# Opening of a two-block layer program with the input first in the queue and the modulation in other PSUM banks, and paired query heads laid out over two key groups

## Chip, cores and metric

One core of a Trainium2 chip runs the whole program. The metric is device time in microseconds (us) of one execution. The kernel before ran three times: median 2925.52, lowest 2924.91, highest 2927.26.

## What is computed

256 latent tokens and 256 context tokens of width 1024 go through two layers of a first block; the latents then go through two layers of a second block, which the change does not touch. In float32:

```python
def layer(x, xc, mod_l, mod_c, ..., mixer, ctx_out):
    # nine modulation vectors per stream: mod = silu(c) @ ada_w + ada_b
    x  = ffn_step(x, sh1, sc1, g1, pre_wi, pre_wo)      # t + 0.5*g*swiglu(rms(t)*(1+sc)+sh)
    xc = ffn_step(xc, ch1, cc1, cg1, pre_wi, pre_wo)
    o_l, o_c = mixer(h_lat=modulate(rms(x), sh2, sc2), h_ctx=modulate(rms(xc), ch2, cc2))
    x = x + g2 * o_l
    x = ffn_step(x, sh3, sc3, g3, post_wi, post_wo)
```

The mixer of layer 1 is `window_gqa`: 16 query heads of width 64 in 4 key groups (head h uses keys and values h // 4), RMS norm with a gain and a rotation on queries and keys, scores against 256 latent keys (masked to a band of 128) and 256 context keys, a softmax with one more logit per head (the sink), the sum over values, then `@ w_o`.

## The kernel before, in words

Activations lie with the channel on the partition and the token in the free dimension. Every large product is made of three: weights and activations are each split in a rounded high part and a remainder, and high*high, high*low and low*high are summed in PSUM (L715 to L717 for dense units, L953 to L955 for the values). A **unit** is a 1 MB block of weights. Sync (SP) loads it into one of four raw buffers, once the unit four back is done (L687; for the first units, once a product of the modulation is done); ScalarE casts it to `w_hi` (L1276); VectorE writes the remainder over the raw buffer (L1820, `split`); TensorE multiplies. Units take the three PSUM pairs `ps0` to `ps2` in turn; a fourth pair, `pm`, holds sums. A planner (`plan_layer0`, `plan_layer1`) writes out the list of stages, and each engine walks that list in its own order.

**The opening.** The stages are `statistics`, `ada`, `norm` and the first FFN. SP's queue holds `vecs` (0.5 MB), the early constants, the first two of eight 1 MB blocks of `ada_w` (columns of the first two modulation vectors), then the input `xs` (2 MB, L689), then the other six blocks. Blocks from the fifth on wait for the product of the block four back (`ada_done`); so do the first FFN units, for blocks 5, 6 and 7. ScalarE squares the input (L1333), VectorE adds the squares (L1916), TensorE sums over partitions into `pm[:, 0]` (L751, `square_sums`), and ScalarE takes ln and exp (L1263, L1265, `rsqrt`). The modulation products use both halves of `pm` as their banks:

```python
    ADA_BANKS = [pm[:, 1, :], pm[:, 0, :]]
    ...
                pe.wait_ge(S["log_ready"], s.b["log_ready"])
```

so TensorE's `ada` waits until ScalarE has read the sum. Its ten steps are four `row` steps (one block, eight matmuls, L852) and a `turn` (16 small matmuls, L857) for each of the two vectors. ScalarE copies the rows out after each pair of row steps (L1300), VectorE adds the bias (L1872) and 1 to the scale (L1862), then splits FFN units 0 and 1, and then starts the norm: for each of eight chunks `scale` (L1936), then two ScalarE passes (`rounded`, L1355 and L1358), then `remainder` (L1944). The first half (`p == 0`) is the latents, the second the contexts. ScalarE casts units 0 and 1 at the end of its `ada`, ahead of the first pass. TensorE's `opening` takes chunk by chunk of unit 0 as the remainders come.

**Keys, values and pairs of layer 1.** The stage `gk` is one unit of keys, `gv` one unit of values, `pairs` the attention. The finishing of a `heads` unit is behind the unit itself: TensorE sums squares and rotates (`head_products`, L932 and L938), ScalarE takes ln and exp (`deviation`, L1263 and L1265), VectorE rotates and scales (`turned`, L2110 to L2124). For the last unit this falls to the stage behind it, here `gv`, whose `values` runs it after the whole unit. In `pairs` TensorE waits for `head_done` of the keys and for ScalarE's copy of the values (L1484). Two heads are worked on at a time, one in partitions 0 to 63 and one in 64 to 127, and both belong to the same key group; so the keys are needed in both halves, and TensorE first multiplies them with a permutation (`swap`, L1076) and VectorE copies that back (L2322). Only then come the scores of step 0 (L1087, and L1090 for the mask), their maximum (L2328), the probabilities (L1593), the scaling (L2360), the transposes (L1099) and the sums over values (L1110), 16 steps in all.

Of the kernel before, what the change touches and what calls it, by code (L numbers as in the profile page):

```python
# [25 lines left out]
P = 128  # L26
D = 1024
KC = D // P
SEQ = 256
# [15 lines left out]
HD = 64  # L45
# [50 lines left out]
for _name, _w in (("ones", P), ("fold", 2), ("eps", 1), ("ident", P), ("blocks", P), ("rot_axial", P), ("rot_part128", P), ("rot_part64", P),  # L96
                  ("swap", P), ("suffix", P), ("cos_axial", SEQ), ("sin_axial", SEQ), ("band", 2 * SEQ),
                  ("causal", 2 * SEQ), ("freq128", 1), ("freq64", 1)):
    CON[_name] = (_at, _w)
    _at += _w  # L100
# [4 lines left out]
def shape_constants():  # L105
# [24 lines left out]
    put("rot_part64", rotation(HD // 8, (HD, HD // 4)))  # L130
    put("swap", np.roll(np.eye(P), HD, axis=0))
    put("suffix", lane[:, None] >= lane[None, :])
# [54 lines left out]
def build(nc, x_t, vecs, consts, positions, cond_rows, ada_first, ada_t, pre_wi, pre_wo, post_wi, post_wo, a_w_qkv, a_w_o, b_w_qkv, b_w_o,  # L187
# [153 lines left out]
    def plan_layer0():  # L341
        statistics(BOTH, None)
        ada(range(0, 2))
        program.append(("begin", 0))
        norm(BOTH, None, mod=(0, 0))
        x = ffn(BOTH, pre_wi[0], pre_wo[0], (0, 2), fills=([(0, range(2, 4))], [(0, range(4, 5))], [(0, range(5, 8))], []))
        norm(BOTH, x, mod=(0, 1), before="heads")
        head_units(Run("dq", 4, KC, 2 * P, cols_of(a_w_qkv[0], 0, 2 * P), "dve"), BOTH, HD, "qk", 0, "rot_axial",
                   "cos_axial", "sin_axial", "a_q_gain")
        dk = head_units(Run("dk", 4, KC, 2 * P, cols_of(a_w_qkv[0], D, 2 * P), "dve"), BOTH, HD, "qk", KC, "rot_axial",  # L350
                        "cos_axial", "sin_axial", "a_k_gain")
        dv = value_units(Run("dv", 4, KC, 2 * P, cols_of(a_w_qkv[0], 2 * D, 2 * P), "act"), 4, "v")
        s = Stage("diff", waits=[("head_done", dk.b["head_done"] + 4), ("psum_read_act", dv.run.f0 + 4)])
        s.takes(scores_ready=2 * NI, score_max=NI, neg_max=NI, probs_ready=2 * NI, prob_sums=NI,
                prob2_scaled=NI, attn_ready=NI, attn_turned=NI, turned_copied=NI, out_head=A_HEADS, out_kept=A_HEADS,
                lam_step=4, lam_exp=1, out_squares=A_HEADS, out_sums=A_HEADS, out_log=A_HEADS, out_rstd=A_HEADS, out_full=A_HEADS, out_hi=A_HEADS, out_ready=A_HEADS)
        run = add(Run("dwo", 4, KC, 2 * P, cols_of(a_w_o[0], 0, 2 * P), "dve"))
        x = Stage("proj", run=run, N=BOTH, gate=(0, 5), x="h", ready=("out_ready", s.b["out_ready"]))
        norm(BOTH, x, mod=(0, 2))
        return ffn(BOTH, post_wi[0], post_wo[0], (0, 8),  # L360
                   fills=([(0, range(8, 9)), (1, range(0, 1))], [(1, range(1, 2))], [(1, range(2, 5))], []))

    def plan_layer1(x):
# [9 lines left out]
        n = B_Q_HEADS // 2 * 2  # L373
        s.takes(s_swap=2, s_swapped=2, s_tables=3, s_scores=n, s_max=n, s_neg=n, s_shift=n, s_probs=2 * n, s_sink=n, s_total=n,
                s_rcp=n, s_attn=2 * n, s_turned=2 * n, s_copied=2 * n, s_chunk=n // 2, s_hi=n // 2, s_out=n // 2)
# [142 lines left out]
    qk, v_lat = over("qk", 0, (2 * KC, BOTH)), over("v_lat", 32, (4, D))  # L518
    gq, gk, gv = over("gq", 0, (KC, SEQ)), over("gk", 8, (4, BOTH)), over("gv", 16, (4, B_KV_HEADS * HD))

# [50 lines left out]
    beside_bank = [ps[2][:, i, :].rearrange("p (m n) -> p m n", m=2) for i in range(2)]  # L571
    ADA_BANKS = [pm[:, 1, :], pm[:, 0, :]]

# [87 lines left out]
    with block:  # L661

        @block.sync
        def _(sp):
            sp.dma_start(vec_sb, vecs[:, :]).then_inc(vec_landed, 16)
            sp.dma_start(con_sb[:, 0:EARLY_CON], consts[:, 0:EARLY_CON]).then_inc(early_landed, 16)
            for kind, n in loads:
                if kind == "chunk":
# [17 lines left out]
                for c0, src in run.src(j):  # L686
                    sp.dma_start(dst[:, :, c0:c0 + src.shape[2]], src).then_inc(landing, 16)  # L687
                if (kind, n) == ("ada", 1):
                    sp.dma_start(xs, x_t.rearrange("(c p) n -> p c n", p=P)).then_inc(x_landed, 16)  # L689
                if (kind, n) == ("unit", 2):  # L690
# [8 lines left out]
        def _(pe):  # L699
# [160 lines left out]
            def ada(s):  # L860
                pe.wait_ge(cond_ready, 1)
                pe.wait_ge(early_landed, 16)
                pe.wait_ge(S["log_ready"], s.b["log_ready"])
                for k in range(len(s.steps)):
                    ada_step(s, k)

            def statistics(s):
                if s.after is not None:
                    return
                pe.wait_ge(early_landed, 16)  # L870
                square_sums(s, 0)

# [69 lines left out]
            def values(s):  # L942

                run = s.run
                for j in range(run.n):
                    u = Unit(run, j)
                    open_unit(u)
                    for i in range(s.tiles):
                        o = ps[u.slot][:, i // 2, (i % 2) * run.cols:(i % 2 + 1) * run.cols]
                        tok = slice(i * P, (i + 1) * P)  # L950
                        for k in range(KC):
                            hi, lo = weights(w_hi[u.slot], u, k, 0, run.cols), weights(w_lo[u.low], u, k, 0, run.cols)
                            pe.matmul(o, h_hi[:, k, tok], hi, start=k == 0, stop=False)  # L953
                            pe.matmul(o, h_hi[:, k, tok], lo, start=False, stop=False)  # L954
                            last = pe.matmul(o, h_lo[:, k, tok], hi, start=False, stop=k == KC - 1)  # L955
                    last.then_inc(unit_done, 1)
                    if s.tail and not j:
                        head_products(s.tail, s.tail.run.n - 1)
# [112 lines left out]
            def pairs(s):  # L1071
                b = s.b
                waits_of(pe, s)
                n = B_Q_HEADS // 2 * 2
                for c in range(2):
                    pe.matmul(bank[c], con("swap"), gk[:, c, :], start=True, stop=True).then_inc(S["s_swap"], 1)  # L1076
                pe.wait_ge(S["s_swapped"], b["s_swapped"] + 2)
                pe.wait_ge(S["s_tables"], b["s_tables"] + 3)
                sides = (slice(0, HD), slice(HD, P))

                def scores(i):
                    hp, q = divmod(i, 2)
                    kv = 2 * hp // B_GROUP
                    if i >= 2:
                        pe.wait_ge(S["s_probs"], b["s_probs"] + 2 * (i - 1))
                    for side, lanes in enumerate(sides):
                        pe.matmul(ps[i % 2][:, side, :], gq[lanes, hp, q * P:(q + 1) * P],  # L1087
                                  gk[lanes, kv // 2 + (0 if kv % 2 == side else 2), :], start=True, stop=False)
                    for side in range(2):
# [12 lines left out]
                def weigh(i):  # L1102
                    hp, q = divmod(i, 2)
                    kv = 2 * hp // B_GROUP
                    pe.wait_ge(S["s_copied"], b["s_copied"] + 2 * i + 2)
                    if q == 0 and hp >= 2:
                        pe.wait_ge(S["s_out"], b["s_out"] + hp - 1)
                    for k in range(4):
                        for side, lanes in enumerate(sides):
                            last = pe.matmul(pm[lanes, hp % 2, q * P:(q + 1) * P], gv[:, k, kv * HD:(kv + 1) * HD],  # L1110
                                             pair_t[:, 2 * (i % 2) + side, k * P:(k + 1) * P], start=k == 0, stop=k == 3)
# [133 lines left out]
            def branch_out(s):  # L1245
                waits_of(pe, s)
                sweep(pe, s.run, lambda u: dense(u, SEQ, x_of(s), s.ready))

            todo = dict(ada=ada, statistics=statistics, ffn_in=dense_run, proj=dense_run, heads=heads, values=values, diff=diff, soft=soft, pairs=pairs,
                        iw=iw, glu=dense_run, cc=cc, plain=plain, gates=gates, stick=stick,  # L1250
# [7 lines left out]
        def _(act):  # L1258
# [213 lines left out]
            def values(s):  # L1472
                run = s.run
                for j in range(run.n):
                    u = Unit(run, j)
                    split_ahead(u)
                    act.wait_ge(unit_done, u.count)
                    for i in range(s.tiles // 2):
# [6 lines left out]
                    last.then_inc(S[run.free], 1)  # L1485
                    if s.tail and not j:
                        deviation(s.tail, s.tail.run.n - 1)
# [324 lines left out]
        def _(dve):  # L1812
# [53 lines left out]
            def ada(s):  # L1866
                dve.wait_ge(vec_landed, 16)
                for i, which in enumerate(s.which):
# [8 lines left out]
                    adjust(one, which)  # L1877
                split(Unit(*units[0]))
                split(Unit(*units[1]))

# [66 lines left out]
            def norm(s):  # L1947
# [4 lines left out]
                for p in range(len(s.parts)):  # L1952
                    for c in range(KC + 2):
                        if c < KC:
                            scale(s, p, c)
                        if c >= 2:
                            remainder(s, p, c - 2)
# [355 lines left out]
            def pairs(s):  # L2313
                b, n = s.b, B_Q_HEADS // 2 * 2
                less_sink = stats[:, 32:32 + B_Q_HEADS]
                waits_of(dve, s)
                nc.vector.tensor_copy(ident_r, con("ident")).then_inc(S["s_tables"], 1)
                nc.vector.tensor_copy(band_r, con("band")).then_inc(S["s_tables"], 1)
                nc.vector.tensor_scalar(less_sink, vec("sink"), -1.0, None, ALU.mult).then_inc(S["s_tables"], 1)
                for c in range(2):  # L2320
                    dve.wait_ge(S["s_swap"], b["s_swap"] + c + 1)
                    nc.vector.tensor_copy(gk[:, 2 + c, :], bank[c]).then_inc(S["s_swapped"], 1)  # L2322
                dve.wait_ge(S["s_tables"], b["s_tables"] + 3)
# [418 lines left out]
def lay_out(inputs):  # L2742
# [18 lines left out]
    put("lambda", np.broadcast_to(arr["a_lambda"][0].reshape(1, -1), (P, 4 * HD)))  # L2761
    put("sink", np.broadcast_to(arr["b_sink"][0].reshape(1, -1), (P, B_Q_HEADS)))
    for l in range(DEPTH):
# [33 lines left out]
```

## Time and profile before

| what | value |
|---|---|
| the profiled execution's own time | 2923.73 us |
| its span | 2922.0 us |
| TensorE, share of the span busy | 96% |
| VectorE, ScalarE, GpSimd | 67%, 40%, 19% |
| mean granted clock of TensorE | 0.986 |
| median of three runs | 2925.52 us |

The span is the time from the first to the last instruction. Busy shares are means over the span; a row of a timeline reads start, duration, engine, line, and in brackets how long the engine had been idle and what it waited for.

### The profile page before, as it was taken

The numbers are of one execution on the slowest core, as the hardware profiler recorded it, in microseconds if no ns is written. First come the engines' busy times: TensorE is split into PE (matmuls) and PEld (weight loads), VectorE is DVE, ScalarE is ACT, GpSimd is POOL, SyncE is SP. The second block draws the span as 40 slices with busy tenths as digits, with TensorE's granted clock in tenths as the row PEclk, the third lists the DMA queues.
The fourth block names the chain that finished last, engine by engine and source line by source line (L and its number), as shares of the span: only waits on it lengthen the run. The fifth ranks groups of instructions, "written<-read, shape, count | busy, mean of one in ns | idle before, by whom it ended". The sixth has DMA issues, their size and how long they took to land.

```text
span 2922.0 us, 43506 instructions
## 1 busy us (share of the span) xinstructions
PE 2794.7 (96%) x18162; PEld 2512.6 (86%) x18162; DVE 1962.8 (67%) x2817; ACT 1176.9 (40%) x1564; POOL 542.0 (19%) x408
## 2 busy tenths in 40 slices
PE   5999999989999999999999999999989999999999
PEld 3888888857888888888877999998989999999999
DVE  3767854385767857557467755887666778867665
ACT  4222244375312133122456434445544444455443
POOL 0200100000100101001000100896000129930000
PEclk8999999999999999999999999999999999999999
DMA  7546532202546544354322575553456565535665
GB/s 255 180 150 201 178 98 87 87 1 73 155 155 202 177 134 152 120 161 152 116 81 59 141 199 153 165 174 118 150 166 179 163 181 155 161 110 180 161 183 140
DMA packets 593171, 427.37 MB, mean 146 GB/s; under 512 B 16848, under 2 KB 571088, under 8 KB 592720
## 3 DMA queue, kind: packets, MB, share of 16 engines
q1 hardware_dynamic: 592976, 424.59, 49.0%
q8 instruction: 144, 2.36, 0.3%
q14 instruction: 51, 0.42, 0.0%
HBM read 423.50 MB, written 1.05 MB: 145 GB/s over the span
## 4 chain that ended last, share of the span: by engine, by line
PE 82%; DVE 9%; ACT 5%; DMA 2%; issue 2%; SPq 0%; ACTq 0%; DVEq 0%
PE ps L715 22%; PE ps L717 22%; PE ps L716 22%; DVE w_lo L1820 4%; ACT w_hi L1276 3%; PE ps L953 1%; PE ps L955 1%; PE ps L954 1%; PE pm L932 1%; PE ps L791 1%; PE ps L829 1%; PE ps L830 1%; PE ps L831 1%; PE ps L792 1%; DMA raw<-in_w_in 1%
## 5 line engine op out<-in xcount | busy, mean ns | idle before, releaser
L715 PE MATMUL ps<-h_hi,w_hi 128*128 128x256 f32 (+1 forms) x3456 | 1106.6, 320 | 24.4 <-DVE w_lo L1820 15.8
L716 PE MATMUL ps<-h_lo,w_hi 128*128 128x256 f32 (+1 forms) x3456 | 1097.2, 317 | 0.0
L717 PE MATMUL ps<-h_hi,w_lo 128*128 128x256 f32 (+1 forms) x3456 | 1097.0, 317 | 0.0
L1820 DVE TENSOR_TENSOR w_lo<-raw,w_hi 128x2048 fp32r<-128x2048 f32 (+2 forms) x376 | 807.1, 2147 | 308.3 <-ACT w_hi L1276 304.9
L1276 ACT CAST w_hi<-raw 128x2048 fp32r<-128x2048 f32 (+2 forms) x376 | 631.1, 1679 | 439.2 <-PE ps L717 292.1
L715 PEld LDWEIGHTS ps<-h_hi,w_hi 128*128 128x128 f32 x3456 | 660.8, 191 | 73.9 <-DVE w_lo L1820 18.9
L716 PEld LDWEIGHTS ps<-h_lo,w_hi 128*128 128x128 f32 x3456 | 661.0, 191 | 43.8 <-issue 0.2
L717 PEld LDWEIGHTS ps<-h_hi,w_lo 128*128 128x128 f32 x3456 | 660.7, 191 | 43.0
L2644 POOL TENSOR_TENSOR act_lo<-sil,act_hi 128x512 fp32r<-128x512 f32 (+1 forms) x132 | 161.7, 1225 | 1716.8 <-DVE act_hi L2064 1326.3
L715 PE MATMUL ps<-act_hi,w_hi 128*128 128x256 f32 (+1 forms) x1122 | 367.7, 328 | 0.8 <-DVE w_lo L1820 0.7
L716 PE MATMUL ps<-act_lo,w_hi 128*128 128x256 f32 (+1 forms) x1122 | 366.5, 327 | 0.0
L717 PE MATMUL ps<-act_hi,w_lo 128*128 128x256 f32 (+1 forms) x1122 | 366.4, 327 | 0.0
L1892 DVE SCALAR_TENSOR_TENSOR dot_t<-chunk_w,cond_all 128x1024 f32<-128x1024 f32 x256 | 311.6, 1263 | 5.6 <-DMA chunk_w<-in_ada_t 5.6
L1426 ACT ACTIVATE sil<-ps 128x512 f32<-128x512 f32 (+1 forms) x88 | 47.9, 544 | 561.8 <-PE ps L717 558.3
L715 PEld LDWEIGHTS ps<-act_hi,w_hi 128*128 128x128 f32 x1122 | 213.3, 190 | 20.5 <-DVE w_lo L1820 1.8
L716 PEld LDWEIGHTS ps<-act_lo,w_hi 128*128 128x128 f32 x1122 | 213.4, 190 | 18.1
L717 PEld LDWEIGHTS ps<-act_hi,w_lo 128*128 128x128 f32 x1122 | 213.4, 190 | 18.0
L2671 POOL TENSOR_SCALAR cb_product<-cb_in,vec_sb 128x256 f32<-128x256 f32 x120 | 183.3, 1538 | 5.9
L1979 DVE SCALAR_TENSOR_TENSOR xs<-ps,mod_sb,xs 128x256 f32<-128x256 f32 x136 | 60.6, 480 | 159.8 <-PE ps L717 159.8
L2062 DVE TENSOR_TENSOR sil<-sil,ps 128x512 f32<-128x512 f32 (+1 forms) x88 | 54.5, 619 | 142.9 <-ACT sil L1426 142.8
L2677 POOL TENSOR_TENSOR cb_sum<-cb_sum,cb_product 128x512 f32<-128x512 f32 x60 | 102.6, 1709 | 5.0
L953 PE MATMUL ps<-w_hi,h_hi 128*128 128x256 f32 x288 | 82.2, 285 | 0.8 <-DVE rope_t L2110 0.8
(295 smaller groups left out, 3258.0 us busy)
## 6 DMA issues: line engine op xcount, KB each, us to landing
chunk_w<-in_ada_t SPq DMA_DIRECT2D x128, 512.0 KB, 3.5
raw<-in_w_in SPq DMA_DIRECT2D x62, 1024.0 KB, 5.3
raw<-in_ffn_pre_wi SPq DMA_DIRECT2D x88, 512.0 KB, 5.2
raw<-in_ffn_post_wi SPq DMA_DIRECT2D x88, 512.0 KB, 5.2
raw<-in_ffn_pre_wo SPq DMA_DIRECT2D x32, 704.0 KB, 4.6
raw<-in_ffn_post_wo SPq DMA_DIRECT2D x32, 704.0 KB, 4.7
raw<-in_w_ffn_gate SPq DMA_DIRECT2D x44, 512.0 KB, 4.0
raw<-in_w_ffn_up SPq DMA_DIRECT2D x44, 512.0 KB, 5.3
```

What stands on the lines that cost most here:

```text
L715: pe.matmul(o, hi, x_hi[:, k, tok], start=k == 0, stop=False)
L716: pe.matmul(o, hi, x_lo[:, k, tok], start=False, stop=False)
L717: return pe.matmul(o, weights(w_lo[u.low], u, k, m * P, P), x_hi[:, k, tok], start=False, stop=k == u.run.kc - 1)
L953: pe.matmul(o, h_hi[:, k, tok], hi, start=k == 0, stop=False)
L1276: nc.scalar.copy(w_hi[u.slot][:, 0:n], whole[:, 0:n]).then_inc(hi_ready, 1)
L1820: nc.vector.tensor_tensor(w_lo[u.low][:, 0:n], whole[:, 0:n], w_hi[u.slot][:, 0:n].bitcast(F32), ALU.subtract).then_inc(lo_ready, 1)
L1892: nc.vector.scalar_tensor_tensor(dot_t[st], chunk_w[n % 2], 1.0, cond_all[:, st, :], ALU.mult, ALU.mult, accum_out=mod_sb[s.layer][:, at_f ...
L1979: last = nc.vector.scalar_tensor_tensor(xs[:, c, tok], o, mod_sb[layer][:, which * KC + c, st:st + 1], xs[:, c, tok], ALU.mult, ALU.add)
L2062: nc.vector.tensor_tensor(sil[:, r, 0:N], sil[:, r, 0:N], ps[u.slot][:, 1, 0:N], ALU.mult).then_inc(S[run.free], 1)
L2644: nc.gpsimd.tensor_tensor(o, whole, hi.bitcast(F32), ALU.subtract).then_inc(S[signal], 1)
L2671: ins = nc.gpsimd.tensor_scalar((product if w else dst)[:, c, :], x, weights_of(c, w), None, ALU.mult)
L2677: nc.gpsimd.tensor_tensor(dst[:, chunks, :], dst[:, chunks, :], product[:, chunks, :], ALU.add).then_inc(S[signal], 1)
```

## The change

The input's transfer moves ahead of all blocks of `ada_w`. The banks of the modulation are those of `ps2`; TensorE's wait for the ln is gone; the sum of squares is multiplied after the third step of the modulation and no longer ahead of it. VectorE splits units 0 and 1 inside the norm's loop, behind the scaling of chunks 1 and 4. For a `values` stage with a single unit (only `gv`), the finishing of the keys is placed behind the first of its four token tiles on TensorE, and before the wait for the unit on ScalarE. The host permutes the query columns, the rows of `w_o` and the sinks so that a pair of heads has one head of each of two key groups; the swap and its copies go, and so do its constant, two of the four chunks of `gk`, and the wait of VectorE ahead of the tables of the mask.

```diff
-        statistics(BOTH, None)
-        ada(range(0, 2))
+        first = statistics(BOTH, None)
+        ada(range(0, 2)).first = first
...
-    ADA_BANKS = [pm[:, 1, :], pm[:, 0, :]]
+    ADA_BANKS = [bank[4], bank[5]]
...
             sp.dma_start(con_sb[:, 0:EARLY_CON], consts[:, 0:EARLY_CON]).then_inc(early_landed, 16)
+            sp.dma_start(xs, x_t.rearrange("(c p) n -> p c n", p=P)).then_inc(x_landed, 16)
...
-                if (kind, n) == ("ada", 1):
-                    sp.dma_start(xs, x_t.rearrange("(c p) n -> p c n", p=P)).then_inc(x_landed, 16)
...
                 pe.wait_ge(early_landed, 16)
-                pe.wait_ge(S["log_ready"], s.b["log_ready"])
                 for k in range(len(s.steps)):
                     ada_step(s, k)
-
-            def statistics(s):
-                if s.after is not None:
-                    return
-                pe.wait_ge(early_landed, 16)
-                square_sums(s, 0)
+                    if k == 2:
+                        square_sums(s.first, 0)
...
+                        if s.tail and run.n == 1 and i == 0:
+                            head_products(s.tail, s.tail.run.n - 1)
                     last.then_inc(unit_done, 1)
-                    if s.tail and not j:
+                    if s.tail and run.n > 1 and not j:
                         head_products(s.tail, s.tail.run.n - 1)
...
-                for c in range(2):
-                    pe.matmul(bank[c], con("swap"), gk[:, c, :], start=True, stop=True).then_inc(S["s_swap"], 1)
-                pe.wait_ge(S["s_swapped"], b["s_swapped"] + 2)
...
-                                  gk[lanes, kv // 2 + (0 if kv % 2 == side else 2), :], start=True, stop=False)
+                                  gk[lanes, hp // B_GROUP, :], start=True, stop=False)
...
                         for side, lanes in enumerate(sides):
+                            kv = 2 * (hp // B_GROUP) + side
...
                     split_ahead(u)
+                    if s.tail and run.n == 1:
+                        deviation(s.tail, s.tail.run.n - 1)
                     act.wait_ge(unit_done, u.count)
...
-                split(Unit(*units[0]))
-                split(Unit(*units[1]))
...
                             scale(s, p, c)
+                        if p == 0 and c in (1, 4):
+                            split(Unit(*units[c // 4]))
...
-                waits_of(dve, s)
                 nc.vector.tensor_copy(ident_r, con("ident")).then_inc(S["s_tables"], 1)
...
-                for c in range(2):
-                    dve.wait_ge(S["s_swap"], b["s_swap"] + c + 1)
-                    nc.vector.tensor_copy(gk[:, 2 + c, :], bank[c]).then_inc(S["s_swapped"], 1)
...
+    heads = np.arange(B_Q_HEADS).reshape(B_KV_HEADS // 2, 2, B_GROUP).transpose(0, 2, 1).reshape(-1)
+    lanes_of = (heads[:, None] * HD + np.arange(HD)[None, :]).reshape(-1)
+    arr["b_w_qkv"] = np.concatenate([arr["b_w_qkv"][:, :, lanes_of], arr["b_w_qkv"][:, :, D:]], axis=2)
+    arr["b_w_o"] = arr["b_w_o"][:, lanes_of, :]
+    put("sink", np.broadcast_to(arr["b_sink"][0][heads].reshape(1, -1), (P, B_Q_HEADS)))
```

## Rows read from the trace of the kernel before

**Rows 1.** The page, part 1: busy us, share of the span, instructions.
```profile
PE 2794.7 (96%) x18162; PEld 2512.6 (86%) x18162; DVE 1962.8 (67%) x2817; ACT 1176.9 (40%) x1564; POOL 542.0 (19%) x408
```

**Rows 2.** The chain that ended last, opening: start, us, what.
```profile
2.73 13.04 DMA xs<-in_x_t
...
22.60 2.06 PE pm L751 x2
...
25.62 4.78 PE pm L852 x24
30.41 8.30 DMA raw<-in_ada_first
...
41.37 7.32 DMA raw<-in_ffn_pre_wi
...
55.42 0.55 PE ps L715
...
60.02 0.21 PE ps L717
...
60.93 0.12 PE ps L717
```

**Rows 3.** Windows: busy of each engine, then clock, DMA share, GB/s.
```profile
22.00:24.00 2.00, 1.40 (x2) 0.50 (x2) 0.46 (x1) 0.00 (x0) 0.00 (x0) 1.00 0.00 0
...
44.00:46.00 2.00, 1.82 (x9) 1.82 (x9) 0.00 (x0) 1.03 (x2) 0.00 (x0) 0.50 1.20 291
```

**Rows 4.** Timeline of PE in the opening: start, us, what, idle before.
```profile
33.80 1.06 PE L852 MATMUL pm<-raw,cond 128*32 128x512 f32 x8
...
38.85 1.94 PE L852 MATMUL pm<-raw,cond 128*32 128x512 f32 x8 [1.21 <-DMA raw<-in_ada_first]
41.54 1.94 PE L852 MATMUL pm<-raw,cond 128*32 128x512 f32 x8 [0.75 <-DMA raw<-in_ada_first]
44.18 3.57 PE L857 MATMUL pm<-con_sb,rows 128*128 128x2 f32 x16 [0.71 <-ACT rows L1300]
```

**Rows 5.** Timeline of ACT and DVE, from the last block to the first product.
```profile
45.10 1.90 ACT L1276 CAST w_hi<-raw 128x2048 fp32r<-128x2048 f32 x1 [0.97 <-DMA raw<-in_ffn_pre_wi]
...
47.79 0.17 DVE L1872 TENSOR_TENSOR mod_sb<-pm,vec_sb 128x16 f32<-128x16 f32 x1 [13.64 <-PE pm L857]
...
50.64 2.29 DVE L1820 TENSOR_TENSOR w_lo<-raw,w_hi 128x2048 fp32r<-128x2048 f32 x1 [0.28 <-ACT w_hi L1276]
52.85 0.75 DVE L1936 TENSOR_TENSOR scaled<-xs,rstd 128x256 f32<-128x256 f32 x2
...
53.90 0.58 ACT L1358 ACTIVATE full<-scaled,mod_sb 128x256 f32<-128x256 f32 x1
...
54.85 0.42 DVE L1944 TENSOR_TENSOR h_lo<-full,h_hi 128x256 fp32r<-128x256 f32 x1
```

**Rows 6.** The chain, last units ahead of the pairs: start, us, what.
```profile
1496.06 0.86 PE ps L938 x4
1508.43 1.73 PE pm L932 x4
```

**Rows 7.** Timeline of all engines, from the values to the pairs.
```profile
1508.47 1.07 ACT L1484 COPY gv<-ps 128x512 f32<-128x512 f32 x2 [8.10 <-PE ps L955]
...
1512.42 0.76 DVE L2110 TENSOR_TENSOR rope_t<-ps,con_sb 128x256 f32<-128x256 f32 x2 [9.40 <-ACT hr L1265]
...
1515.35 3.78 PE L1076 MATMUL ps<-gk,con_sb 128*128 128x512 f32 x4 [4.34 <-DVE gk L2124]
1519.92 2.08 PE L1087 MATMUL ps<-gk,gq 64*128 64x512 f32 x4 [0.78 <-DVE gk L2322]
...
1525.20 1.23 DVE L2328 TENSOR_REDUCE stats<-ps 128x2 f32<-128x1024 f32 x1 [0.76 <-PE ps L1090]
...
1525.78 1.13 PE L1087 MATMUL ps<-gk,gq 64*128 64x512 f32 x4 [0.62 <-ACT probs L1593]
```

**Rows 8.** Windows: the first scores; clock is the third figure from the end.
```profile
1519.90:1525.40 5.50, 5.25 (x12) 1.81 (x12) 1.75 (x4) 1.12 (x3) 0.00 (x0) 0.57 0.00 0
```

More of the change, by code:

```diff
@@ L96 @@
 for _name, _w in (("ones", P), ("fold", 2), ("eps", 1), ("ident", P), ("blocks", P), ("rot_axial", P), ("rot_part128", P), ("rot_part64", P),
-                  ("swap", P), ("suffix", P), ("cos_axial", SEQ), ("sin_axial", SEQ), ("band", 2 * SEQ),
+                  ("suffix", P), ("cos_axial", SEQ), ("sin_axial", SEQ), ("band", 2 * SEQ),
                   ("causal", 2 * SEQ), ("freq128", 1), ("freq64", 1)):
@@ L130, in shape_constants @@
     put("rot_part64", rotation(HD // 8, (HD, HD // 4)))
-    put("swap", np.roll(np.eye(P), HD, axis=0))
     put("suffix", lane[:, None] >= lane[None, :])
@@ L373, in plan_layer1 @@
         n = B_Q_HEADS // 2 * 2
-        s.takes(s_swap=2, s_swapped=2, s_tables=3, s_scores=n, s_max=n, s_neg=n, s_shift=n, s_probs=2 * n, s_sink=n, s_total=n,
+        s.takes(s_tables=3, s_scores=n, s_max=n, s_neg=n, s_shift=n, s_probs=2 * n, s_sink=n, s_total=n,
                 s_rcp=n, s_attn=2 * n, s_turned=2 * n, s_copied=2 * n, s_chunk=n // 2, s_hi=n // 2, s_out=n // 2)
@@ L518, in build @@
     qk, v_lat = over("qk", 0, (2 * KC, BOTH)), over("v_lat", 32, (4, D))
-    gq, gk, gv = over("gq", 0, (KC, SEQ)), over("gk", 8, (4, BOTH)), over("gv", 16, (4, B_KV_HEADS * HD))
+    gq, gk, gv = over("gq", 0, (KC, SEQ)), over("gk", 8, (2, BOTH)), over("gv", 16, (4, B_KV_HEADS * HD))
     gates_sb = over("gates_sb", 0, (2 * KC, SEQ))
@@ L1082, in scores @@
                     hp, q = divmod(i, 2)
-                    kv = 2 * hp // B_GROUP
                     if i >= 2:
@@ L1103, in weigh @@
                     hp, q = divmod(i, 2)
-                    kv = 2 * hp // B_GROUP
                     pe.wait_ge(S["s_copied"], b["s_copied"] + 2 * i + 2)
@@ L1247, in branch_out @@
                 sweep(pe, s.run, lambda u: dense(u, SEQ, x_of(s), s.ready))
-            todo = dict(ada=ada, statistics=statistics, ffn_in=dense_run, proj=dense_run, heads=heads, values=values, diff=diff, soft=soft, pairs=pairs,
+            todo = dict(ada=ada, ffn_in=dense_run, proj=dense_run, heads=heads, values=values, diff=diff, soft=soft, pairs=pairs,
                         iw=iw, glu=dense_run, cc=cc, plain=plain, gates=gates, stick=stick,
@@ L1485, in values @@
                     last.then_inc(S[run.free], 1)
-                    if s.tail and not j:
+                    if s.tail and run.n > 1 and not j:
                         deviation(s.tail, s.tail.run.n - 1)
@@ L2761, in lay_out @@
     put("lambda", np.broadcast_to(arr["a_lambda"][0].reshape(1, -1), (P, 4 * HD)))
-    put("sink", np.broadcast_to(arr["b_sink"][0].reshape(1, -1), (P, B_Q_HEADS)))
+    heads = np.arange(B_Q_HEADS).reshape(B_KV_HEADS // 2, 2, B_GROUP).transpose(0, 2, 1).reshape(-1)
[3 more added lines that the diff above has]
+    put("sink", np.broadcast_to(arr["b_sink"][0][heads].reshape(1, -1), (P, B_Q_HEADS)))
     for l in range(DEPTH):
```

## The prediction

> **What bounds the kernel.** I read the page first: TensorE is busy for 2794.7 of 2922.0 us [rows 1], so time can only be had where it waits, and what shortens a wait of TensorE shortens the whole, as long as what comes behind is ready. The change touches two such places, so I read the chain of waits, the timeline and the windows there.
>
> In the **opening** the first dense product starts at 55.42. The chain to it is: the input's transfer until 15.8, the sum of squares on TensorE at 22.60, the first row products only at 25.62, behind the ln, then the transfers of the other blocks until 38.7, and the transfer of unit 1 until 48.7 [rows 2]. In between, the transfers stand still: 0 GB/s from 22 to 24 us [rows 3], because the four raw buffers are full and no row product has freed one. The tail is VectorE's: the modulation is ready at 48.2 (the bias at 47.79 and one short step), two splits follow (the second 50.64 to 52.93), the scaling starts at 52.85, the remainder ends at 55.27, and the product follows [rows 2, 5].
>
> At the **pairs** the last value product ends at 1508.4; then come 1.73 us of sums and 0.86 of rotations for the keys [rows 6], ln and exp on ScalarE until 1512.4, VectorE until 1515.3, the swap until 1519.1, its second copy, and the first scores at 1519.92. TensorE had been idle for 4.34 us before the swap [rows 7], and the first scores ran at a granted clock of 0.57 on average [rows 8].
>
> **The change, part by part: the opening.** Two blocks of `ada_w` no longer lie ahead of the input. Blocks landed 2.7 us apart (products at 38.85 and 41.54, both waiting for a transfer) [rows 4]. So the input lands at 15.8 - 2 x 2.7 = 10.4, and block 0 at 13.1. From the input's landing to the sum of squares were 6.8 us (15.8 to 22.60) [rows 2]: ready at 17.2. TensorE takes rows 0 and 1 as they land, row 2 at 18.5, 1.9 us at the lower clock, then the sum (2.06) until 22.5, then row 3. No later block waits: block 4 is issued at 15.0, when the queue still holds two, and block 7 at about 24.5, when the queue holds two or three. The queue stays full, and block 7 lands at 13.1 + 7 x 2.7 = 32. The FFN units followed the last block 3.6 us apart (casts at 45.10 and, from the chain, 48.7) [rows 2, 5], at 291 GB/s [rows 3]: 35.6 and 39.2. That is 9.5 us earlier than 48.7. The issues that the input is moved past, those of the blocks, cost SP about half a microsecond and nothing on the path.
>
> Next, VectorE. Row 7 takes 1.94 from 32 on, the row copy about 0.7, the turn 3.57 [rows 4], bias and 1 about 0.4: modulation ready at 38.6. VectorE scales chunks 0 and 1 and splits unit 0 until 41.7. ScalarE casts unit 1 from 39.2 to 41.1, and only then takes the first pass. From the first pass (0.5 before the row at 53.90) to the first product were 2.0 us [rows 2, 5]: with VectorE ready at 41.7, the first product starts at **43.2**, 12.2 us earlier.
>
> That is not all kept. The split of unit 1 (2.29) now stands in the loop, behind the scaling of chunk 4 and ahead of the remainder of chunk 2. ScalarE needs about 1.0 for the two passes of a chunk (0.58 each, overlapping), so that scaling is done some 1.5 us after the first product starts, the split 3.8 and the remainder of chunk 2 some 4.3 after it. TensorE has eaten chunks 0 and 1 by then: six products each at 0.21 [rows 2], 2.6 us. It **waits 1.8**. Later remainders come faster than 1.3 us apart, so no other wait follows. The clock: before, TensorE ran 4.9 us of products at 0.21 before they fell to 0.12 [rows 2]. If those 4.9 us are counted anew from the end of the stall, 2.6 us more are run at the lower clock, which cost 1.1; if they count from the first product, the opening has 0.8 less to pay than before. So the opening gives 12.2 - 1.8 - 1.1 = 9.3 or 12.2 - 1.8 + 0.8 = 11.2. I take **10.0**, nearer the first, as the 4.9 us of the row were unbroken.
>
> What must be ready behind: the contexts' remainders and unit 2 all hang on VectorE and on the queue, which start 9.5 to 12 us earlier too. The sum of work on VectorE is unchanged. The rest of that FFN is TensorE's, so nothing takes the gain back.
>
> A row against this: the idle stretches in the opening come with the lower clock, 0.50 at 44 to 46 us [rows 3], and after 4.34 us of idling at 1515 the clock was down too [rows 7, 8]. The Trainium skill ("TensorE: Matmul & The Clock Gate", "HAM oscillation — how this bites in real kernels") has it that short groups of matmuls with waits between them send the array back to half rate each time. By that rule the new stall costs its clock as well, and the opening gives 9.3.
>
> **The finishing of the keys.** The 1.73 + 0.86 = 2.6 us of sums and rotations [rows 6] go from behind the values into them. TensorE does the same work: last value product at 1511.0 instead of 1508.4. ScalarE had been idle for 8.10 us and VectorE for 9.40 before their next work [rows 7]; that idle time hides the ln, exp and the four VectorE steps. The sums would be asked for at about 1499.6, so the keys are done 1515.3 - 1508.4 + 1499.6 = 1506.5, and a split standing before them adds perhaps 0.5. That is 4 us ahead of need; if the cover were gone it would cost up to 6.9. The tables of the mask on VectorE (0.6) fall into the same gap. ScalarE copies the values in 1.07 [rows 7], from 1511.1 on, and this is the wait left: scores at **1512.2**, 7.7 earlier.
>
> **The swap** (3.78 and a copy of 0.7) is gone and lies in that 7.7. The permuted heads use as many matmuls of the same shapes. **The clock**: TensorE idles 1.1 instead of 4.34. From first scores to the second maximum were 5.28 (1519.92 to 1525.20) at clock 0.57; with scores at 1.13 and a mask of 0.5 [rows 7], the maximum of 1.23 and two small steps, they are 3.2. That is another 2.1, as VectorE paces these 16 steps. Bounds for this term: 0 (clock down anyway) to 2.1. I take 2.1: TensorE has worked without a break until then, and the one row of a fall here stands behind an idle stretch four times as long. Pairs: 7.7 + 2.1 = **9.8**.
>
> **Sum**: 10.0 + 9.8 = 19.8 off the profiled execution's 2923.7 gives 2903.9. The median of the runs shown is 1.8 above that execution, so I forecast 2905.6.
>
> **Rivals.** (a) *Rows become the bound.* If all of TensorE's work in the opening stays at the lower clock, then rows 3 to 7 and both turns (5 x 1.8 + 2 x 3.57 from 22.5, with copies 1.4 and the ln, 1.5) reach 41.5 and not 38; with the bias and the split, the first product is at 45 and the opening gives 7.5. At the higher clock a row took 1.06 against 1.94 [rows 4], and the dense stretch from 18 us on makes that likely. Time: 2908. Chance 0.15. (b) *Only one place pays.* The keys finish late, or the opening's lead is given back in the first FFN, whose transfers and VectorE steps are dense: half the sum, 2915. Against it: 8 to 9 us of idle time as cover. Chance 0.08. (c) *Other side: the clock stays down.* With the new stall in the opening, dense products could go on at 0.21 instead of 0.12. At 0.09 each it takes 220 products to eat 19.8 us and about 280 to be slower than 0.2%; the first four half units hold 192 and the next unit 48 wider ones. Time 2933. Against it: the clock rose after 4.9 us of products before. Chance 0.02. (d) *It doesn't do what it says.* The input was not late for anyone but the ln, and the first place is moved as much by the freed banks; if the transfers don't stay full, block 7 lands 3 to 5 us later, and the time is 2909. Chance 0.1.
>
> **How the numbers follow.** The forecast has 0.65 (0.4 of it with the clock counted anew behind the stall, 0.25 without), (a) 0.15, (d) 0.1, (b) 0.08, (c) 0.02. Its own bounds are 9.3 to 11.2 and 7.7 to 9.8, with 1.5 for the landing times: 2902 to 2909. With (a) and (d), and a run's scatter of 1, I give 2901 to 2911.5. A measurement of this kernel can tell about 0.2%, 5.9 us, from no change. Faster takes the forecast, (a), (d) and most of (b): 0.94; same the rest of (b): 0.04; slower (c): 0.02.
>
> **What would show it.** Right: transfers without a gap until about 50 us; row 0 at 13; block 7 at 32; first dense product at 43, a wait of about 2 us behind its first twelve products; no swap, keys done near 1507 less the opening's lead, scores 1.1 us behind the values' last product at full clock. Wrong: a gap in the transfers, a first product after 46, TensorE waiting for `head_done`, or first scores of 2 us.

## The result, and the profile after

The changed kernel took 2912.31 us (median of six runs, 2909.25 to 2915.68) against 2925.25 of the kernel before: ratio 0.9954 (0.9941 to 0.9967), which is 12.9 us faster by the medians and 13.5 by the ratio. Two later sets gave 0.9947 (0.9935 to 0.996) and 0.9945 (0.9932 to 0.9957), 15 to 16 us. The forecast was 19.8. The profiled execution took 2913.32 us, its span is 2911.5.

The opening in the chain that ended last (start, us, what) answers to [rows 2]:

```profile
3.99 16.50 DMA raw<-in_ada_first
20.53 1.94 PE ps L850 x8
22.46 2.02 PE pm L749 x2
24.51 0.69 ACT rstd L1254
25.23 0.63 ACT rstd L1256
...
26.99 1.95 PE ps L855 x16
28.94 4.45 PE ps L850 x24
...
33.39 0.54 SPq L687
33.98 7.32 DMA raw<-in_ffn_pre_wi
41.37 1.76 issue
43.13 0.60 ACT h_hi L1346
```

The ln and the exp no longer hold the first row product, which started at 15.20. They still stand on this chain: ScalarE does them at 24.51, ahead of its copies of the first rows, and the first turn, rows 4 to 6 and the issue of unit 1 at 33.39 follow. That issue set no landing, though, as the queue never ran empty: unit 0 landed at 37.7 and unit 1 at 41.3, 3.6 us apart as before. The same stretch in the windows, GB/s last (the kernel before moved 381 and 410 from 4 to 6 us and nothing from 22 to 24):

```profile
4.00:5.00 1.00, 0.00 (x0) 0.00 (x0) 0.00 (x0) 0.52 (x2) 0.00 (x0) 1.00 0.82 218
5.00:6.00 1.00, 0.00 (x0) 0.00 (x0) 0.00 (x0) 0.98 (x1) 0.00 (x0) 1.00 0.79 240
...
22.00:24.00 2.00, 2.00 (x6) 0.50 (x2) 0.00 (x0) 0.00 (x0) 0.00 (x0) 1.00 1.05 387
```

No gap any more at 22 us, but a slow start. The timelines of TensorE, ScalarE and VectorE answer to [rows 4, 5]:

```profile
15.20 1.93 PE L850 MATMUL ps<-raw,cond 128*32 128x512 f32 x8 [15.20 <-DMA raw<-in_ada_first]
...
34.12 1.07 PE L850 MATMUL ps<-raw,cond 128*32 128x512 f32 x8 [0.77 <-DMA raw<-in_ada_first]
...
45.15 0.55 PE L713 MATMUL ps<-h_hi,w_hi 128*128 128x256 f32 x1 [6.06 <-DVE h_lo L1935]
...
49.23 0.58 PE L713 MATMUL ps<-h_hi,w_hi 128*128 128x256 f32 x1 [1.18 <-DVE h_lo L1935]
...
53.43 0.28 PE L714 MATMUL ps<-h_lo,w_hi 128*128 128x256 f32 x1
```

```profile
12.39 4.27 ACT L1324 ACTIVATE sq<-xs 128x512 f32<-128x512 f32 x8 [6.40 <-DMA xs<-in_x_t]
...
40.09 2.28 DVE L1813 TENSOR_TENSOR w_lo<-raw,w_hi 128x2048 fp32r<-128x2048 f32 x1
...
41.32 1.90 ACT L1267 CAST w_hi<-raw 128x2048 fp32r<-128x2048 f32 x1 [1.72 <-DMA raw<-in_ffn_pre_wi]
...
46.55 2.28 DVE L1813 TENSOR_TENSOR w_lo<-raw,w_hi 128x2048 fp32r<-128x2048 f32 x1
```

The first dense product starts at 45.15 instead of 55.42. After twelve products, 2.9 us, TensorE waits 1.18 us for the remainder that stands behind the split at 46.55. The products fall from 0.41 to 0.28 us (as recorded) only at 53.4, 8.3 us after the first; before it took 4.9.

The pairs answer to [rows 7]:

```profile
1496.86 1.12 ACT L1254 ACTIVATE hr<-pm,con_sb 128x1024 f32<-128x1024 f32 x1 [1.18 <-PE pm L925]
1501.30 0.68 DVE L2117 TENSOR_TENSOR gk<-gk,hr 128x512 f32<-128x512 f32 x1
1506.35 1.07 ACT L1477 COPY gv<-ps 128x512 f32<-128x512 f32 x2 [7.28 <-PE ps L948]
1507.52 1.13 PE L1078 MATMUL ps<-gk,gq 64*128 64x512 f32 x4 [1.21 <-issue]
1511.07 1.22 DVE L2317 TENSOR_REDUCE stats<-ps 128x2 f32<-128x1024 f32 x1
```

The keys are done at 1502, 5.5 us ahead of need. The scores start 1.2 us behind the last value product and 0.1 behind the end of ScalarE's copy of the values, and at the full clock.

**Leads by place.** To see where time is won I put executions beside each other at three places: the first narrow cast of ScalarE in the first FFN (1408 columns), its last cast ahead of the pairs, and its first cast behind them. The first of these in the changed kernel:

```profile
149.61 1.36 ACT L1267 CAST w_hi<-raw 128x1408 fp32r<-128x1408 f32 x1
```

It stands at 157.56 in the kernel before. With two more profiles of each kernel (`again`, `again_2`, `before_again`, `before_2` below) the places read:

| execution | first FFN | ahead of pairs | behind pairs | between the last two | span |
|---|---|---|---|---|---|
| before | 157.56 | 1498.48 | 1577.67 | 79.2 | 2922.0 |
| `before_again` | 158.21 | 1499.85 | 1579.01 | 79.2 | 2925.9 |
| `before_2` | 157.49 | 1500.46 | 1577.52 | 77.1 | 2921.3 |
| changed | 149.61 | 1493.79 | 1563.91 | 70.1 | 2911.5 |
| `again` | 148.69 | 1490.49 | 1561.79 | 71.3 | 2908.3 |
| `again_2` | 146.81 | 1488.18 | 1559.53 | 71.4 | 2908.0 |

Means of three: the opening gives 157.75 - 148.37 = 9.4, the pairs 78.5 - 70.9 = 7.6, together 17.0; by the spans it is 13.8. The other 3.2 us are given back where nothing was changed: 0.6 between the first FFN and the pairs, 2.5 behind them.

### The profile page after: what moved, and what is told of

Read it like the earlier page. It is cut to its first block, busy times and chain, and to the rows that moved or that the text cites. A ratio compares the mean times of both kernels' runs of the same rounds, so it can differ in the third digit from the quotient of the medians.

```text
span 2911.5 us, 43492 instructions
## 1 busy us (share of the span) xinstructions
PE 2794.8 (96%) x18158; PEld 2515.8 (86%) x18158; DVE 1959.5 (67%) x2815; ACT 1176.4 (40%) x1564; POOL 540.1 (19%) x408
## 4 chain that ended last, share of the span: by engine, by line
PE 82%; DVE 8%; ACT 5%; DMA 2%; issue 2%; SPq 0%; ACTq 0%; DVEq 0%
PE ps L713 23%; PE ps L714 22%; PE ps L715 22%; DVE w_lo L1813 4%; ACT w_hi L1267 3%; PE ps L946 1%; PE ps L947 1%; PE ps L948 1%; PE pm L925 1%; PE ps L789 1%; PE ps L827 1%; PE ps L828 1%; PE ps L829 1%; PE ps L790 1%; DMA raw<-in_w_in 1%
```

## The experiments

**The same kernels again.**

> The changed kernel once more, for a second profile and more times. Theory A (the clock of TensorE falls in other waits from execution to execution): the same first product near 45.2 us and the same lead at the pairs, but stretches at the lower clock in other places than 1454 to 1461 us, and times spread over some 6 us around 2912. Theory B (the change itself makes a later stage slower): the loss of 1.65 us near 1460 us and of 1.0 near 1490 us stands in the same places again.

> The kernel before once more, for a second profile. Theory A: its stretches at the lower clock beyond the opening move too, and against its own first profile it gains and loses 0.5 to 3 us at single waits. Theory B: every wait lies where it lay, within 0.3 us.

> The changed kernel a third time. The places say: 8 to 9 us of lead behind the opening, 8 to 9 across the pairs, 16 to 18 together; the times said 12.9 and 15.3. Theory A (scatter of the clock's falls in both kernels): over all rounds the difference comes to 15 to 16 us. Theory B (something behind the pairs costs 3 us each time): 13 us again, and the lead shrinks behind the pairs against each profile of before.

> The kernel before a third time. Theory A: its profile differs from its first two by up to 4 us at single waits, and shows a fall of the clock near 1463 us in this or another execution, as the kernel with only the pairs' part did. Theory B: no fall there, as in its first two.

`again`: 2911.23, ratio 0.9947. `again_2`: 2911.70, 0.9945. `before_again`: 2926.94, 1.0 (0.9991 to 1.0009). `before_2`: 2925.90, 0.9996 (0.9987 to 1.0005). Theory A holds for single waits: two executions of the same program drift up to 4 us apart and together again over stages where nothing differs (the first profile of before and `before_again` are 0.6 us apart at the first FFN, 1.4 at 1498 us and 3.9 at 2118). One place is near 1460 us, where the clock fell in `before_2` and not in the kernel before's first profile (the granted clock is the third figure from the end):

```profile
1460.00:1475.00 15.00, 13.83 (x107) 13.57 (x108) 11.03 (x19) 12.47 (x22) 0.00 (x0) 1.00 0.39 133
```

```profile
1460.00:1475.00 15.00, 13.40 (x91) 13.02 (x92) 9.88 (x14) 11.28 (x19) 0.00 (x0) 0.89 0.40 137
```

The opening scatters too. In `again_2` the clock rose at the end of the stall, in the changed kernel's first profile 4 us after that. Of all thirteen executions below with the stall, the clock rose at its end in two (`again_2`, `cast_later`) and 2.9 to 5.3 us after it in eleven. There the low clock lasted 7.2 to 9.3 us from the first product, against 3.5 to 6.1 in the five executions without the stall. For the first two, these windows hold the end of the first twelve products, the stall and what follows (`again_2` first):

```profile
46.00:50.00 4.00, 2.82 (x21) 2.52 (x20) 3.85 (x8) 2.60 (x6) 0.00 (x0) 0.86 1.01 386
```

```profile
46.00:50.00 4.00, 2.82 (x13) 2.53 (x13) 3.79 (x6) 2.60 (x6) 0.00 (x0) 0.50 1.01 400
```

Same busy time, 21 products against 13. Of the 2.8 us between 146.81 and 149.61 in the table the input's landing, 1.4 us earlier, is one half; the rest, by subtraction, I put down to the clock. Theory B is not ruled out for the end of the program: behind the pairs the three changed executions took 1346.5 to 1348.5 us, the three of before 1343.7 to 1346.9, though that code is the same. The time at the lower clock there doesn't account for it: `again` had 33 us of it and took 1346.5, the first profile of before 42 us and took 1344.3.

**Each part alone.** `opening_only` is the kernel before with the diff's hunks in `plan_layer0`, the queue, the banks, `ada`, and the norm; `pairs_only` has all the others.

> Only the opening's part of the change; keys, values and pairs as before. Theory A: 8 us faster than before (7.95 in the traces, behind the first units), give or take 2 by the clock. Theory B (part of the opening's lead is given back later): 4 to 5 us faster.

> Only the keys' finishing and the pairs' layout; the opening as before. Theory A: 9.4 us faster than before (4.7 to 14.1 us of lead across the pairs in the traces), give or take 2. Rival: the lower clock that the first scores had before is paid in another wait, and it is 7 us or less.

`opening_only`: 2917.82, ratio 0.9969 (0.9956 to 0.9981), 9 us; its lead in the first FFN is 9.1, as theory A said. `pairs_only`: 2920.55, 0.9981 (0.9972 to 0.999), 5.6 us; 71.4 us from cast to cast. That is the rival's size, less than 7, and below the 7.4 to 11.4 of theory A. The two parts, 9.1 and 5.6, add to 14.7, as much as both together took off within the noise. And `opening_only`, with the *old* pairs, took only 77.1 us from cast to cast: the clock fell for 3.4 us at 1510 in place of the 10.2 that the first profile shows. `before_2` is like it, and `before_again` like the first profile, so the old pairs had the high price in two of three executions of the kernel before.

**Where in the opening.** Four kernels, each against the changed one:

```diff
# x_third (x_second: behind ("ada", 0))
-            sp.dma_start(xs, ...)            # ahead of the loop
+                if (kind, n) == ("ada", 1):
+                    sp.dma_start(xs, ...)
# wait_back
-    ADA_BANKS = [bank[4], bank[5]]
+    ADA_BANKS = [pm[:, 1, :], pm[:, 0, :]]
+                square_sums(s.first, 0)
+                pe.wait_ge(S["log_ready"], s.b["log_ready"])
# splits_ahead: both splits back at the end of VectorE's ada
```

> The changed kernel with the input's transfer back behind the first two blocks of ada_w; all else as changed. The input landed at 12.39 us where 10.4 was forecast, and the transfers moved 218 and 240 GB/s from 4 to 6 us. Theory A (a slow start of the input's own transfer when it is first): block 0 lands before 9 us, the sum of squares is ready at 22.5, and unit 1 lands up to 2 us earlier than 41.3; first dense product 43 to 45. Theory B (place in the queue is all there is): unit 1 at 41.3 give or take 0.3 and the first dense product at 45.2.

> The changed kernel with the input behind the first block of ada_w. With the input first, the transfers moved 216 to 269 GB/s at 4 to 6 us in every execution; with two blocks ahead 369 to 410 there and 225 to 291 for one microsecond at 10. Theory A (being first in the queue is what makes the input's transfer slow): full rate at 4 to 6 us, unit 1 lands about 1 us earlier than the 40.1 to 41.3 of input first, first dense product near 43.5. Theory B (it is slow wherever it is): the same dip of 1 to 2 us at 6 to 8 us, nothing won.

> The changed kernel with the modulation back in the banks of the sums and behind the ln: input first, sum of squares and ln ahead of the first row. Theory A (the freed banks keep the queue full): row 0 at about 23 instead of 15.2, transfers idle from about 23 to 26, unit 1 lands 3 to 5 us later, and the lead behind the opening falls from 8 to about 4 us. Rival (input first is what pays): lead stays at 7 to 8.

> The changed kernel with both splits of VectorE back ahead of the norm's loop. First dense product 2.8 us later, at 48.0, with no stall behind the first twelve products: 1.6 us of lead lost if only start and stall count; nothing lost or up to 1 us won if the clock rises sooner without the stall.

Leads in the first FFN, against the mean of before (157.75), where six executions with the changed opening gave 8.1 to 10.9: `x_third` 6.9, `x_second` 8.5, `wait_back` 5.3, `splits_ahead` 9.2, one execution each. Ratios 0.9954 (0.9938 to 0.9971), 0.9944 (0.993 to 0.9957), 0.9964 (0.995 to 0.9977), 0.9949 (0.9933 to 0.9965). So:

- The freed banks are the largest part tried, 3 to 4 us: with the wait back the first product is at 48.10, 3.6 us behind the mean of the six (44.6), and the lead 3.7 less than their mean (9.0). The queue runs dry, though not for as long as in the kernel before:

```profile
22.00:24.00 2.00, 2.00 (x12) 0.52 (x16) 0.00 (x0) 0.54 (x1) 0.00 (x0) 1.00 0.02 6
```

- Input first is worth 1 to 2 us over third place (first product at 45.96, lead 2.1 less than the mean; nothing that the times can tell) and nothing over second. Theory A for its slow transfer falls in both kernels. In `x_second` the transfers moved 279 and 332 GB/s from 4 to 6 us and 281 and 268 from 6 to 8, so the dip goes with the input; it landed at 15.0, in third place at 15.7. In `x_third` the first rows are started at 7.5 and 10.1, and then TensorE waits for the sum of squares at 22.40, with row 3 behind it; buffers come free later, and the queue runs dry from 31 to 34 us (64, 0 and 60 GB/s), so that unit 1 lands at 42.1. What the first place pays is the early sum of squares, which keeps rows and queue going:

```profile
7.49 1.93 PE L851 MATMUL ps<-raw,cond 128*32 128x512 f32 x8 [7.49 <-DMA raw<-in_ada_first]
...
22.40 2.08 PE L750 MATMUL pm<-scaled,con_sb 128*128 128x512 f32 x2 [2.05 <-DVE scaled L1908]
```

```profile
31.00:34.00 3.00, 3.00 (x20) 0.61 (x16) 0.00 (x0) 0.00 (x0) 0.00 (x0) 1.00 0.14 41
```

- The splits inside the loop gained nothing: ahead of it the first product is 2.5 us behind the mean, at 47.02, but there is no stall, the clock rises 3.5 us after it, and the lead is the same.

**The cast that holds the first pass.** ScalarE waits for unit 1 to land before it takes the first chunk. `cast_later` moves that cast behind the passes of chunk 1, and the split of unit 1 from chunk 4 to behind the remainder of chunk 1, so the two moves are tried together, though only the cast stands ahead of the first product; `pool_split` gives the split to GpSimd as well.

```diff
# ScalarE, ada                                  # ScalarE, norm, p == 0
-                split(Unit(*units[1]))
+                        if p == 0 and c == 1:
+                            split(Unit(*units[1]))
# VectorE, norm: split of unit 0 at c == 1; of unit 1 behind the remainder at c == 3
# pool_split: that one on GpSimd, behind hi_ready of unit 1
```

> The changed kernel with ScalarE's cast of unit 1 moved behind the passes of chunk 1, and VectorE's split of unit 1 behind the remainder of chunk 1. Theory: the transfer of unit 1 no longer holds the first pass. First pass at 39.9, first dense product at 43.2 instead of 45.2, stall of about 1.3; 1.5 to 2 us more lead behind the opening. Rival (VectorE's split of unit 0 holds the first remainder anyway): under 0.5.

> The kernel with the later cast and split of unit 1 once more, with more rounds. Theory A (its lead of 12.3 us behind the opening is its own): 12 again within 1 us, and some 3 us faster than the changed kernel in the times, 0.9935 of before. Theory B (an early rise of the clock was luck of one execution): first product at 42.3 again, but a lead of 9.5 to 10.5.

> The changed kernel with ScalarE's cast of unit 1 behind the passes of chunk 1 and the split of unit 1 on GpSimd, idle there until then. Theory A (the stall keeps the clock down): first dense product at 42.3, no stall, 0.8 to 2 us more lead behind the opening than the 12.3 of the later cast alone. Theory B (GpSimd needs 5 us or more for it and slows VectorE beside it): the next stall stands ahead of unit 1, and the lead is 11 or less.

> The input behind the first block, and the later cast and split of unit 1. Theory A: first dense product 1 us earlier than the 42.0 to 42.3 of the later cast alone, lead behind the opening 12 to 13 us, 0.993 of before. Theory B: no different from the later cast alone.

`cast_later`: 2910.18, 0.9938 (0.9923 to 0.9953), lead 12.5; `cast_later_again`: 2907.57, 0.9946 (0.9932 to 0.9959), lead 11.2. The leads are above the 8.1 to 10.9 of the changed opening, within 1 us of the 12 of theory A, and the 12.5 is with the clock's early rise. The ratios' intervals overlap those of the changed kernel, so the times alone don't show a gain. The first product at 42.34 and 42.01, where 43.2 was expected, shows that the cast had held it; the stall is 0.77:

```profile
42.34 0.55 PE L713 MATMUL ps<-h_hi,w_hi 128*128 128x256 f32 x1 [4.11 <-DVE h_lo L1936]
...
46.01 0.39 PE L713 MATMUL ps<-h_hi,w_hi 128*128 128x256 f32 x1 [0.77 <-DVE h_lo L1936]
```

`x2_cast` (input second, and the later cast) is the best: 2906.60, 0.9928 (0.9916 to 0.9941), though its profile has a lead of 10.8 and its first product at 42.97, no earlier than the later cast alone. It beats the changed kernel of the same set by 5 us in the medians; the intervals still overlap. `pool_split`: 2911.45, 0.9956 (0.9943 to 0.9968), lead 10.0: theory B, but with the stall in another place: 3.00 us behind the first twelve products. GpSimd took 4.52 us and VectorE's next step, 0.42 alone, took 3.85 beside it:

```profile
42.73 4.52 POOL L2728 TENSOR_TENSOR w_lo<-raw,w_hi 128x2048 fp32r<-128x2048 f32 x1 [42.24 <-ACT w_hi L1267]
```

```profile
43.67 3.85 DVE L1928 TENSOR_TENSOR scaled<-xs,rstd 128x256 f32<-128x256 f32 x1 [1.13 <-ACT full L1348]
```

**The two parts of the pairs.** Both with the changed opening. `layout_only` takes the `run.n == 1` lines out again; `finish_only` keeps them but has the old layout and its swap.

> The changed kernel with the keys' finishing back behind the values: the swap is gone, the early finishing too. From ScalarE's last cast ahead of the pairs to the first cast behind them took 79.2 us before, 77.1 with the opening's part alone, and 70.1 to 71.4 as changed. Theory: keys done 6.9 us behind the last value product and scores straight after, 4.6 us before the old place: 73 to 75 us. Rival (the two parts each give their own share whatever the other does): the same 74, and the early finishing alone then also gives 4 or more.

> The opening's part and the early finishing of the keys, with the old layout and its swap. Theory: the swap starts when the values are copied, 1.1 us behind their last product, and takes 4.6 with its copies: scores 3.1 us earlier than in the kernel with the opening's part alone, 74 us from cast to cast. Rival (an idle stretch no longer brings the clock down, which pays more): 72.

`layout_only`: 2918.71, 0.9971 (0.9962 to 0.998), 76.4 us from cast to cast; `finish_only`: 2911.39, 0.9951 (0.9937 to 0.9965), 72.5. My theory gave 73 to 75 and 74: the layout alone gave less, and the early finishing alone came near the 72 of the rival, a clock that no longer falls. The layout alone leaves TensorE idle, and it meets the lower clock:

```profile
1511.32 2.08 PE L1076 MATMUL ps<-gk,gq 64*128 64x512 f32 x4 [4.99 <-DVE stats L2307]
```

With the early finishing alone the swap runs at the full clock, 1.96 us where [rows 7] have 3.78, and so do the scores:

```profile
1505.21 1.96 PE L1072 MATMUL ps<-gk,con_sb 128*128 128x512 f32 x4 [1.25 <-ACT gv L1482]
1507.95 1.13 PE L1083 MATMUL ps<-gk,gq 64*128 64x512 f32 x4 [0.79 <-DVE gk L2320]
```

So of 77.1 to 79.2 us the early finishing takes 5 to 7 off, and the layout 1 to 2 on top. Alone the layout takes 1 to 3 off here, and nothing that the times can tell from `opening_only` (0.9971 against 0.9969). Part of that is again the clock: with equal falls, 10.2 us (`layout_only` against 79.2) or none (`finish_only` against the 70.1 of the changed kernel's first profile), the layout is worth 2.8 and 2.4.

## Why the prediction was wrong

Direction and places were right; the size was too large, by 4 us in the last two sets and by 6 in the first. The time of the first set lies outside the range by 0.8 us, that of the third by 0.2. Of the sum 10.0 + 9.8, the step that failed is the second term of the pairs, "another 2.1" for the clock; the opening's term was 0.6 too large, and another 3.2 us, which no term stands for, were given back in unchanged stages.

- **"Another 2.1" for the clock at the pairs: wrong, it measured nothing.** From the first scores to the first cast behind the pairs the three executions of before took 57.7, 57.7 and 56.0 us, the three changed ones 56.4, 57.6 and 57.6: the same on average. By the places the pairs gave 7.6 and not 9.8, by the times of `pairs_only` 5.6. Two things were wrong. The old price, 10.2 us at the low clock, was read from one execution; `before_again` had it too, but in `before_2` and `opening_only` it was 3.4, and the first scores of `before_2` took 1.13:

```profile
1521.53 1.13 PE L1087 MATMUL ps<-gk,gq 64*128 64x512 f32 x4 [0.78 <-DVE gk L2322]
```

  And after the change the clock still fell for 3.4 us in ten of twelve executions with both parts at the pairs, 5 to 7 us behind the first scores. TensorE had idled 1.21 us ahead of them and 1.92 us once between the steps:

```profile
1505.00:1517.00 12.00, 10.08 (x56) 6.04 (x56) 8.93 (x23) 7.47 (x22) 0.00 (x0) 0.86 0.21 72
```

  (`again`; the same stretch of the changed kernel's first profile had 1.00.) I had argued that TensorE's unbroken work ahead of the scores would keep the clock up; it did so for the scores of the first steps only. The two executions without this fall (the first profile and `cast_later`) had 6.8 us of low clock near 1450 instead, where eight of the ten had 3.4 and two none. So what the clock costs at one wait is not independent of the waits ahead of it; why it fell where it did stays open.
- **Scores 7.7 us earlier**: right, 7.6 on average; in the first profiles it is 21.4 from the cast ahead of the pairs to the first scores before, and 13.7 after. The keys were done 5.5 us ahead of need, where 4 or more was forecast.
- **The queue stays full**: right (387 GB/s at 22 us). **Where it starts: wrong.** "So the input lands at 10.4" took two blocks off the landing time of the input and assumed its own transfer unchanged. It landed at 11.0 to 12.8 in every execution with the input first, with 186 to 283 GB/s moved from 4 to 6 us, where the kernel before moved 361 to 410. Block 0 (15.20, forecast 13.1), unit 1 (41.3, forecast 39.2) and the first product (45.15, forecast 43.2) are late by the same 2 us; in `again_2` by 0.7.
- **Split in the loop**: a stall as forecast, 1.2 us and not 1.8. I had counted the remainder of chunk 2 4.3 us behind the first product and the twelve products as 2.6; it ended 4.0 behind it, and they took 2.9.
- **The clock in the opening**: bounds of 1.1 lost to 0.8 won. The losing side held in eleven of thirteen executions with the stall, the first profile among them. The 4.9 us of the row were themselves one execution's: the others without a stall had 3.5 to 6.1. The Trainium skill's section ("TensorE: Matmul & The Clock Gate", "HAM oscillation — how this bites in real kernels") tells of waits longer than the groups of matmuls between them. In the changed kernel the stall, 1.18 us, is shorter than the 2.9 us of products ahead of it, so the case is not that one, though these eleven went the same way. Sum of the opening: 9.4 over three executions, 8.1 to 10.9 over six, forecast 10.0.
- **What nothing accounts for**: the places add to 17.0, the spans to 13.8, the sets of times to 13 to 16. The changed kernel lost 0.6 us on average between the first FFN and the pairs, and 2.5 behind the pairs. All executions there lie between 1343.7 and 1350.3 us, so three against three can't tell scatter from a loss; two of the three of before are the shortest of all eighteen. This stays open, and so does why the input's transfer is slow; a split of it into smaller transfers wasn't tried.
- **The rivals**: (a) gave the first product at 45, where it came, but rows were not the bound: row 7 took 1.07 at the higher clock and had waited for its block. (b) came as near in time as (d), at 2915 against 2909, but both places paid. (d) was right that the freed banks pay more than the input's own place, 3 to 4 us against 1 to 2; its mechanism, a gap in the transfers, did not happen in the changed kernel, only with the input third. (c) did not happen.

None of the signs named for "wrong" showed, neither a gap, nor a first product after 46, nor a wait for `head_done`, nor first scores of 2 us: the list looked at the places of the change, and what was missing lay in the landing of the input, in a fall of the clock behind the first scores, and in stages further on.

## What to carry to other kernels

A transfer's time is not only its bytes and its place: take the rate from a row of that very transfer before moving it to the front. When a gain hangs on the clock of TensorE, one profile of the kernel before is one draw; price the term from its lowest case, or look at several executions first. And where a tail of small steps stands between two dense stages, work the tail into the stage ahead of it: here that alone gave most of the pairs' gain, by the idle time and by swap and first scores at the full clock.

## What the runs showed of the hardware

- In `pool_split` GpSimd's subtraction over 128x2048 took 4.52 us where VectorE takes 2.28 in the changed kernel, and a step of VectorE that takes 0.42 alone, issued beside it, took 3.85.
- In the eleven executions with the input first the transfers moved 186 to 283 GB/s from 4 to 6 us. With the input second they moved 266 to 334 from 4 to 8 us, and with the first two 1 MB blocks ahead 361 to 410 from 4 to 6.
- Weights whose rows are 512 bytes landed at 290 GB/s (34 to 42 us in the changed kernel), the blocks of `ada_w` ahead of them at 385 to 390.
- In unchanged stages the granted clock fell or did not fall from one execution of the same program to the next. At the old pairs, 10.2 us of it against 3.4 went with 79.2 us against 77.1 from cast to cast.
- A stall of 0.8 to 3.0 us behind 2.9 us of products went with a later rise of the clock, 7.2 to 9.3 us behind the first product in eleven of thirteen executions, against 3.5 to 6.1 in five without it.
